# Sum of experts by two diagonal 64x64 blocks instead of one 128x128 product

## The diff under test

Instead of a 128x128 diagonal, ScalarE writes for each expert a [128, 64] tile: in partitions 0 to 63 the diagonal of the first 64 tokens, and in 64 to 127 that of the other 64. TensorE multiplies each half of 64 rows alone and writes it to its own 64 PSUM partitions. Each matmul becomes two, in the same bank. The constants grow by 64 columns, and two small scratch areas are moved.

```diff
+BLOCK_ROWS = 64
+C_ID, C_ND, C_IOTA, C_SEL, C_ONE, C_DIAG, C_END = 0, 128, 640, 656, 680, 681, 681 + BLOCK_ROWS
...
-        DG = DGS.rearrange("p (b n) -> p b n", b=4)
+        DG = DGS[:, 0:4 * BLOCK_ROWS].rearrange("p (b n) -> p b n", b=4)
...
+        diagonals = CST[:, C_DIAG:C_DIAG + BLOCK_ROWS]
...
                 for hf in range(2):
-                    m = mm(PS[:, hf, :], DG[:, (p * 128 + j) % 4, :], x[:, 1024 + hf * 512:1536 + hf * 512], j == 0, j == 127)
+                    for r in range(0, 128, BLOCK_ROWS):
+                        rows = slice(r, r + BLOCK_ROWS)
+                        m = mm(PS[rows, hf, :], DG[rows, (p * 128 + j) % 4, :], x[rows, 1024 + hf * 512:1536 + hf * 512], j == 0, j == 127)
                 m.then_inc(*up("pe.vsum", p, j))
...
-                copy(DG[:, n % 4, :], ident, AV[:, j:j + 1]).then_inc(*up("a.diag", p, b - 1))
+                copy(DG[:, n % 4, :], diagonals, AV[:, j:j + 1]).then_inc(*up("a.diag", p, b - 1))
...
+    cst[np.arange(128), C_DIAG + np.arange(128) % BLOCK_ROWS] = 1
```

More of the change, by code:

```diff
@@ L24 @@
 EPS = 1e-6
-C_ID, C_ND, C_IOTA, C_SEL, C_ONE, C_END = 0, 128, 640, 656, 680, 681
+BLOCK_ROWS = 64
+C_ID, C_ND, C_IOTA, C_SEL, C_ONE, C_DIAG, C_END = 0, 128, 640, 656, 680, 681, 681 + BLOCK_ROWS
 C_SM = C_ND
@@ L252, in build @@
         up, at, last, landed = T.up, T.at, T.last, T.landed
-        EPSC = sb("EPSC", 32)[:, 0:1]
+        FIRSTS = sb("FIRSTS", 32)
+        COND, EPSC = FIRSTS[:, 0:24], FIRSTS[:, 24:25]
         X = sb("X", 2048)[:, :].rearrange("p (t d) -> p t d", t=2)
@@ L277, in build @@
         CST = sb("CST", C_END)[:, :]
-        SC = sb("SC", 320)[:, :]
+        SC = sb("SC", 288)[:, :]
         MGB = sb("MGB", 1536)[:, :]
@@ L296, in sc @@
             return SC[:, o:o + w]
-        COND = sc("cond", 24)
         def slot(u):
```

## The program it belongs to

```python
def expert_block(args):                      # 128 tokens at a time
    hc, ec, gc = args
    uc = jnp.take(u, ec, axis=0)
    a = jnp.einsum('cd,ced->ce', hc, uc)
    act = jax.nn.gelu(a, approximate=False) * gc
    vc = jnp.take(v, ec, axis=0)
    return jnp.einsum('ce,ced->cd', act, vc)
...
x = x + g2 * peer_ffn(h2, peer_wq[l], peer_subkeys[l], peer_u[l], peer_v[l])
```

## Baseline

| | |
|---|---|
| measured time | 2221.07 us (2218.53 to 2223.43) |
| profiled execution, own time | 2220.92 us |
| its span | 2218.9 us |
| PE busy | 2025.9 us (91%) |
| DVE busy | 1479.6 us (67%) |
| ACT busy | 814.7 us (37%) |
| POOL busy | 622.9 us (28%) |
| DMA | 739.36 MB, 333 GB/s over the span |
| gathers (software queue) | 587.24 MB, 63.1% of 16 engines' span |
| mean granted PE clock | 0.979 |

### One profiled run, no edit

How to read it: one execution, slowest core, us unless ns; L and a number is a source line. 1 busy time by engine, 2 the same in 40 slices (tenths; PEclk the granted TensorE clock), 3 DMA queues, 4 the chain that set the end, 5 groups by cost and what they waited for, 6 DMA issues and landing times.

```text
span 2218.9 us, 25775 instructions
## 1 busy us (share of the span) xinstructions
PE 2025.9 (91%) x8812; PEld 1223.1 (55%) x8812; DVE 1479.6 (67%) x3293; ACT 814.7 (37%) x2373; POOL 622.9 (28%) x564
## 2 busy tenths in 40 slices
PE   6988998888998888999987988888999999999998
PEld 5555554443544443655543434335779945778953
DVE  2338867888576777778677677664657764557765
ACT  2215644545454444456444444443340001341000
POOL 1115444344444443444343544441000000000000
PEclk9999999999999999999999999999999999999999
DMA  9999999999999999999999999997242453252441
GB/s 394 426 410 426 395 426 427 427 426 427 427 426 427 425 427 381 419 412 389 427 426 427 427 427 426 426 427 324 108 186 114 155 196 129 96 209 77 174 169 66
DMA packets 104582, 739.36 MB, mean 333 GB/s; under 512 B 11874, under 2 KB 12290, under 8 KB 16003
## 3 DMA queue, kind: packets, MB, share of 16 engines
q0 software_dynamic: 80640, 587.24, 63.1%
q1 hardware_dynamic: 23812, 150.49, 17.4%
HBM read 736.64 MB, written 1.05 MB: 332 GB/s over the span
## 4 chain that ended last, share of the span: by engine, by line
PE 59%; DMA 20%; DVE 12%; ACT 6%; issue 2%; POOL 1%; DVEq 0%; ACTq 0%; POOLq 0%
PE PS L651 57%; DMA BIG<-in_uv,EID 16%; DVE BIG L1875 4%; DMA BIG<-in_wada 2%; DMA MOD<-in_uv,EID 2%; ACT DG L1142 1%; ACT L1355 1%; DVE MOD L1875 1%; DVE H L1528 1%; ACT AV L1142 1%; ACT L1346 1%; PE PS L763 1%; DVE BIG L1538 1%; DVE SC L1620 1%; PE PS L730 1%
## 5 line engine op out<-in xcount | busy, mean ns | idle before, releaser
L651 PE MATMUL PS<-BIG,DG 128*128 128x512 f32 (+1 forms) x2156 | 900.8, 585 | 145.5 <-ACT DG L1142 123.9
L1875 DVE CUSTOM_DVE_ANT_0 BIG<-BIG,H 128x1024 f32<-128x1024 f32 x455 | 558.1, 1227 | 275.5 <-DMA BIG<-in_uv,EID 245.4
L591 POOL DMA_INDIRECT BIG<-in_uv,EID x455 | 526.0, 1156 | 681.9 <-PE PS L651 643.2
L651 PEld LDWEIGHTS PS<-BIG,DG 128*128 128x128 f32 (+1 forms) x2156 | 342.4, 182 | 597.6 <-issue 301.5
L1355 ACT ACTIVATE AV<-AV 128x1 f32<-128x1 f32 x512 | 102.9, 201 | 555.0 <-DVE AV L1875 554.1
L651 PE MATMUL PS<-BIG,HT 128*128 128x256 f32 (+3 forms) x1216 | 292.2, 396 | 1.6 <-ACT HT L1142 0.9
L651 PEld LDWEIGHTS PS<-BIG,HT 128*128 128x128 f32 x1216 | 224.7, 191 | 65.0 <-issue 40.5
L651 PEld LDWEIGHTS PS<-HT,BIG 128*128 128x128 f32 x1664 | 210.1, 195 | 32.2 <-issue 28.9
L1142 ACT ACTIVATE DG<-CST,AV 128x128 f32<-128x128 f32 x512 | 205.5, 401 | 51.1 <-PE PS L651 3.7
L651 PE MATMUL PS<-HT,BIG 128*128 128x128 f32 (+1 forms) x1664 | 216.2, 286 | 0.0
L651 PE MATMUL PS<-BIG 128*128 128x512 f32 (+6 forms) x504 | 164.6, 497 | 0.0
(11 more groups left out here) (201 smaller groups left out, 1843.1 us busy)
## 6 DMA issues: line engine op xcount, KB each, us to landing
BIG<-in_wada POOLq DMA_DIRECT2D x43, 1024.0 KB, 19.0
BIG<-in_wup SPq DMA_DIRECT2D x32, 1024.0 KB, 6.4
BIG<-in_wdn SPq DMA_DIRECT2D x32, 1024.0 KB, 6.1
BIG<-in_win SPq DMA_DIRECT2D x27, 1024.0 KB, 7.7
BIG<-in_wq SPq DMA_DIRECT2D x21, 1024.0 KB, 9.1
BIG<-in_wout SPq DMA_DIRECT2D x19, 1024.0 KB, 9.1
BIG<-in_uv,EID POOLq DMA_INDIRECT x455, 16.8
MOD<-in_wada POOLq DMA_DIRECT2D x5, 1024.0 KB, 14.6
```

The source lines that it names most:

```text
L591: pool.e.indirect_dma_start(out=slot(u), out_offset=None, in_=I[f"uv{l}"], in_offset=bass.IndirectOffsetOnAxis(ap=EID[:, t * 128 + j:t * 1 ...
L651: return pe.e.matmul(dst, a, b, start=start, stop=stop)
L1875: v.e.tensor_tensor_reduce(out=slot(u)[:, 0:1024], in0=slot(u)[:, 0:1024], in1=H[:, t, :], scale=1.0, scalar=0.0, op0=ALU.mult, op1=ALU.ad ...
```

## Measured

Run time stayed within half a per cent, up by 0.24%.

The changed kernel takes 2224.86 us (median, 2223.04 to 2227.55) against 2219.86 us for the kernel before, measured beside it: ratio 1.0024, 95% interval 1.0018 to 1.0030, so 5.0 us slower.

The account below looks back on a forecast made before the run. The prediction took the expert gathers' DMA transfers to set the pace, with PE runner-up. Saturated DMA 0, changeovers that stick out +5, clock and copy -3 gave about +2 us: 2223 us, range 2208 to 2250.

Parts of the forecast that it names:

- no difference: Whole kernel: time within 0.2% of the kernel before, chance 0.43, beside 0.22 for faster and 0.35 for slower.
- sum of +2 us: Whole kernel: saturated DMA 0, changeovers that stick out +5, clock and copy at tile borders -3.
- The step taken without a row: Block products on PE: two row halves can share a PSUM bank over disjoint partitions and run side by side.
- costly rival: Block products: halves wait for each other in the shared bank, 3.4 us per product against 2.46, about 2940 us; chance 7%.
- 0.1 to 0.3 us for a pair of them: PE between experts: both changeovers, into blocks and back, 50 to 150 us of PE over 512 experts.
- 150 us of PE's idle time: PE's idle time before the diagonal products, 150 us, hides most of the changeovers' time.
- saturated: Expert gathers from 300 to 1200 us: DMA share 1.00 or 1.01, so transfers set the pace and add 0.
- the release of a slot is not what starves the queue: Gather queue: slot release does not starve it, so the copy's gain, at most 55 us of ACT, stays hidden.
- The +5 us for what sticks out: Expert stage: changeover time on PE not hidden by its idle time, +5 us on the kernel.
- The -3 us given to clock and copy: Tile borders: shorter diagonal copy (401 ns toward 294) and granted clock rising from 0.95 to 0.98 toward 1.00, -3 us.

## Looking back

### Why the prediction was right on the balance, and which of its steps missed

The forecast was 2223 us (2208 to 2250), most likely no difference, with a sum of +2 us. The measured time is 2224.86 us against 2219.86, +0.24% (0.18 to 0.30%): inside the range, and just over the border that it drew for "no difference", to which it had given 0.43 against 0.35 for slower.

**What set the time.** Each move of PE between full-array products and 64x64 blocks, a changeover, costs some 0.18 us, and this reaches the end only in the third of the four passes of 128 experts. At its start PE is busy without a break for 117 us (868.8 to 985.7 before the change), and it frees later the slots that the gathers fill, so that the transfers come short. With the blocks in that pass alone the kernel took 2225.94 us against 2219.39; with blocks in all passes but that one, 2219.03. With half the blocks but 256 changeovers in place of 87 in that pass, it took 2234.99 against 2218.19. From 870 to 1200 us, about the third pass, the transfers ran at 392 to 406 GB/s in the four kernels that have changeovers there, and at 409 to 414 in the three that have none.

**The halves run side by side: right.** The step taken without a row, that the two halves may write one PSUM bank in disjoint partitions at once, held: 24 block records took 5.29 us from start to start where 12 full ones took 5.15. The prediction's costly rival, halves that wait for each other and so 2940 us, didn't occur. The Trainium skill, "TensorEngine Tiling (Array Packing)", Restrictions and Gotchas, says that different row tiles cannot access the same PSUM bank at the same time; here two of them wrote one bank, each its own 64 partitions, with no loss of pace, so the measurement decides for this layout.

**Changeovers: mechanism right, both factors off.** The prediction estimated 0.1 to 0.3 us for a pair of them, into the blocks and back, and took a pair for each of 512 experts. The trace shows about 0.36 us for a pair, and 152 pairs, since several experts often follow one another on PE. By luck the errors met in a product of some 55 us (an estimate, 304 changeovers at 0.18 us), at the low end of the 50 to 150 that was named. The same page of the Trainium skill, Tiling Modes, Key Properties, says that changing the tiling mode drains the engine; the trace agrees: the first weight load of the other shape came after 0.81 us of waiting and not 0.24, together with its own product and not ahead of it.

**What sticks out of the slack: size near, reason missing.** The prediction set 150 us of PE's idle time, summed over the whole expert stage, against the changeovers, read a DMA share of 1.00 in 300 us windows as "saturated" and put the transfers at nothing, and held that the release of a slot is not what starves the queue. Nine tenths of the changeovers' time did hide. But in 50 us windows PE was busy for 50.00 of 50 from 900 to 950 us before the change, and the transfers fell there from 422 to 395 GB/s after it. The +5 us for what sticks out came from no row; that the third pass grew by 6.4 us in the profiles, and the kernel by 6.6 us with the blocks in that pass alone, is near it by luck.

**The gains: mostly absent, and the term that was too large.** The -3 us given to clock and copy were too many: with the blocks and the narrow copy in all passes but the third the kernel gained 0.4 us, and the interval runs from a gain of 2.7 to a loss of 1.3 us. The copy went from 401 to 348 ns, 27.5 us of ScalarE; with the full-width copy put back the kernel took 2224.88 us, the same as the change. In single profiles the second pass kept 1.1 us of it (345.58 and 345.71 us with the narrow copy, 346.74 to 346.79 in the five kernels without). The granted clock rose from 0.979 to 0.986 over the span, and no run gives it a price. The first pass's end scatters by 2 us between profiles of kernels that are the same up to there (519.47 to 521.54), so the 2.3 us that the changed kernel seemed to gain there are not put down to anything.

**Records: rightly left out of the sum.** With full products cut into halves of 256 columns, as many records as the change has and no changeovers, the kernel took 2219.19 us against 2219.39.

Left open: why a full PE costs nothing in the second pass. It is busy there without a break from 541.3 to 633.0 us, with 21 changeovers, and the transfers stay at 419 to 428 GB/s; in the third pass they had already dropped to 351 and 345 GB/s in places before the change. No run tests the link by way of late slots by itself: GpSimd's waits for PE from 870 to 1050 us were 94.0 us before and 100.6 after, but also 97.8 in the kernel without blocks in that pass. Left open too: whether the narrow copy with full products everywhere would gain (not tried), and why the third pass was 2 us shorter with the wide copy than with the narrow one in the single profiles (353.68 against 355.82 us), which the medians don't show.

### What to carry to other kernels

Splitting this product into blocks of the array that stream the same columns took no PE time away (3.58 us for two experts where the full products took 3.43), though it left out half of the array's multiplications, all of them by zeros. Before such a split, count how often the engine moves between block and full-array products in its program order, at about 0.18 us each here, and set that against the idle time of the tightest stretch, not of the stage. Windows of 300 us hid the 100 us in which PE was full and the transfers came short; windows of 25 or 50 us show them, before anything is changed. Look for both at once, as a full PE without short transfers cost nothing here.

### What the runs showed that was not expected

A second load of weights, one for each 256 columns, cost nothing here: with half-width products the weight loads were busy for 262.49 us of a 330 us window and the kernel took 2219.19 us against 2219.39. And two block matmuls of 512 columns, writing the two halves of the partitions of one bank, take one step of 0.43 us together, which is the step of a single full record.
